# PEER's first products as 256-column products throughout, with gate sums inside a slab and two own waits

**Trace summary.** How to read it: one execution, slowest core, us unless ns; L and a number is a source line. 1 busy time by engine, 2 the same in 40 slices (tenths; PEclk the granted TensorE clock), 3 DMA queues, 4 the chain that set the end, 5 groups by cost and what they waited for, 6 DMA issues and landing times. The chain is left out here.

```text
span 2070.9 us, 37858 instructions
## 1 busy us (share of the span) xinstructions
PE 2037.1 (98%) x13979; PEld 1891.7 (91%) x13979; DVE 1578.8 (76%) x3004; ACT 1257.3 (61%) x2727; POOL 1129.0 (55%) x614
## 2 busy tenths in 40 slices
PE   9899999999999999999999999999999999999999
PEld 8789998888999999877999888899999988997888
DVE  8658966677699999665797677769999978467676
ACT  6455467777566666554546777766666655555443
POOL 2237877777677874003788777768777515000000
PEclk9999999999999999999999999999999999999999
DMA  5145656555799999554565555578999966335554
GB/s 174 51 158 167 197 188 189 178 182 183 254 342 367 363 345 333 151 161 131 163 200 188 184 183 182 184 250 312 378 360 357 339 198 199 110 123 173 187 190 152
DMA packets 151095, 451.78 MB, mean 218 GB/s; under 512 B 20720, under 2 KB 25584, under 8 KB 150912
## 3 DMA queue, kind: packets, MB, share of 16 engines
q1 hardware_dynamic: 127936, 381.64, 55.6%
q0 software_dynamic: 22688, 67.72, 8.6%
q10 hardware_dynamic: 288, 0.01, 0.0%
HBM read 439.14 MB, written 9.44 MB: 217 GB/s over the span
## 5 line engine op out<-in xcount | busy, mean ns | idle before, releaser
L252 ACT ACTIVATE hi<-raw 128x1024 fp32r<-128x1024 f32 (+2 forms) x705 | 738.7, 1048 | 424.0 <-PE bank L1584 113.2
L261 POOL TENSOR_TENSOR lo<-raw,hi 128x1024 fp32r<-128x1024 f32 x266 | 638.8, 2411 | 174.3 <-ACT hi L252 172.8
L261 DVE TENSOR_TENSOR lo<-raw,hi 128x1024 fp32r<-128x1024 f32 (+2 forms) x439 | 531.5, 1214 | 178.9 <-ACT hi L252 177.9
L1619 PE MATMUL bank<-pe_middle,hi 128*128 128x384 f32 x2048 | 410.7, 341 | 1.0 <-DVE pe_hidden L1968 0.8
L1619 PEld LDWEIGHTS bank<-pe_middle,hi 128*128 128x128 f32 x2048 | 348.5, 189 | 2.1 <-DVE pe_hidden L1968 1.5
L1570 PE MATMUL bank<-xx,hi 128*128 128x512 f32 x1176 | 301.4, 395 | 0.0
L1584 PEld LDWEIGHTS bank<-xx,lo 128*128 128x128 f32 x2048 | 271.4, 189 | 13.3
L1584 PE MATMUL bank<-xx,lo 128*128 128x256 f32 x2048 | 282.4, 281 | 0.0
L1624 PE MATMUL bank<-pe_middle,lo 128*128 128x192 f32 x2048 | 267.1, 271 | 0.0
L1624 PEld LDWEIGHTS bank<-pe_middle,lo 128*128 128x128 f32 x2048 | 265.5, 191 | 0.0
L1570 PEld LDWEIGHTS bank<-xx,hi 128*128 128x128 f32 x1176 | 217.5, 188 | 40.6
(11 more groups left out here) (449 smaller groups left out, 3377.9 us busy)
## 6 DMA issues: line engine op xcount, KB each, us to landing
raw<-in_peer_u SPq DMA_DIRECT2D x256, 512.0 KB, 3.5
raw<-in_peer_v SPq DMA_DIRECT2D x256, 512.0 KB, 5.9
raw<-in_w_gate_up SPq DMA_DIRECT2D x44, 512.0 KB, 4.0
raw<-in_w_in SPq DMA_DIRECT2D x34, 512.0 KB, 4.4
raw<-in_gla_w_in SPq DMA_DIRECT2D x24, 512.0 KB, 3.9
raw<-in_w_down SPq DMA_DIRECT2D x22, 512.0 KB, 4.3
raw<-in_w_query SPq DMA_DIRECT2D x16, 512.0 KB, 3.6
pe_aside<-pe_stage SPq DMA_DIRECT2D x32, 256.0 KB, 4.3
```

Of the source, the lines that this page charges most:

```text
L252: act.activation(k.hi[:, n % RING, at_hi:at_hi + x * e], k.raw[:, n % RAW, 0:x * e], ACT.Copy).then_inc(k.hi_done, 1)
L261: eng.tensor_tensor(k.lo[:, n % RING, at_lo:at_lo + x * e], k.raw[:, n % RAW, 0:x * e], k.hi[:, n % RING, at_hi:at_hi + x * e].bitcast(F32 ...
L1619: pe.matmul(k.bank[V_BANK[c]][:, 0:2 * TD], cols, middle[:, v % MID].rearrange("p s t -> p (s t)"), start=(v == 0), stop=False, skip_group ...
```

**Timings so far.**

| what | before |
|---|---|
| median of 3 runs | 2071.97 us (2070.41 to 2073.83) |
| the profiled execution: time, span | 2072.65 us, 2070.9 us |
| TensorE products busy | 2037.1 us (98% of the span) |
| TensorE weight loads busy | 1891.7 us (91%) |
| VectorE busy | 1578.8 us (76%) |
| ScalarE busy | 1257.3 us (61%) |
| GpSimd busy | 1129.0 us (55%) |
| folds on VectorE (L1960), 168 of them | 115.8 us busy, 689 ns each |
| granted TensorE clock, mean | 0.994 |

**Task.**

```python
def peer_ffn(x, w_query, sub_keys, u_tab, v_tab):
    ...
        q = (xi @ w_query).reshape(B, T, PEER_HEADS, 2, PEER_HALF)
        s = jnp.einsum('bthcd,cnd->bthcn', q, sub_keys).astype(jnp.float32)
        s_top, i_top = lax.top_k(s, PEER_TOPK)
        ...
        gate = jax.nn.softmax(best, axis=-1)
        u = u_tab[idx]
        h = jax.nn.gelu(jnp.einsum('bthkd,btd->bthk', u, xi).astype(jnp.float32), approximate=False)
        w = (gate * h).astype(xi.dtype)
        return jnp.einsum('bthk,bthkd->btd', w, v_tab[idx])
```

**Patch.** All 128 slabs take the form of the first 44: 24 products of 256 columns, with the high part kept at the shifted place (`SKEW`). The fold, its buffer and its semaphore go, and the GELU reads PSUM directly. The gate sums of a slab now stand between its high and its low products, not behind the slab. In slabs 2 and 10 of a layer (`STEPS`), TensorE waits, between the high and the low products, on a semaphore that its own last high x high product raises.

```diff
-            add_slab(k, k.dram["peer_u"][l, i], KD, P, k.lo_pool, (0 if i >= LEAD else SKEW, SKEW))
+            add_slab(k, k.dram["peer_u"][l, i], KD, P, k.lo_pool, (SKEW, SKEW))
...
+STEPS = (2, 10)
...
                     ps = first_ps(i)
                     pe.wait_ge(k.hi_done, u0 + i + 1)
-                    if i >= LEAD:
-                        for c in range(KD - 1):
-                            pe.matmul(k.bank[i % 3][:], hi[:, r, c * P:(c + 1) * P],
-                                      k.xx[:, c].rearrange("p s t -> p (s t)"), start=(c == 0), stop=False,
-                                      skip_group_check=True)
-                    else:
-                        for c in range(KD):
-                            cols = slice(SKEW + c * P, SKEW + (c + 1) * P)
...
-                            pe.matmul(ps, hi[:, r, cols], k.xh[:, c], start=(c == 0), stop=False)
-                            pe.matmul(ps, hi[:, r, cols], k.xl[:, c], start=False, stop=False)
+                    for c in range(KD):
+                        cols = slice(SKEW + c * P, SKEW + (c + 1) * P)
...
+                        last = pe.matmul(ps, hi[:, r, cols], k.xh[:, c], start=(c == 0), stop=False)
+                        if c == KD - 1 and i in STEPS:
+                            last.then_inc(stepped.sem, 1)
+                        pe.matmul(ps, hi[:, r, cols], k.xl[:, c], start=False, stop=False)
+                    for g in PAIR_AT.get(i, ()):
+                        sums(g)
+                    if i in STEPS:
+
+                        pe.wait_ge(stepped.sem, stepped.at(STEPS.index(i) + 1))
                     pe.wait_ge(*k.lo_at[u0 + i])
                     for c in range(KD):
                         cols = slice(SKEW + c * P, SKEW + (c + 1) * P)
-                        last = pe.matmul(ps, lo[:, r, cols], k.xh[:, c], start=False,
-                                         stop=(c == KD - 1 and i < LEAD), skip_group_check=(i >= LEAD))
-                    if i >= LEAD:
-                        last = pe.matmul(k.bank[i % 3][:], hi[:, r, (KD - 1) * P:KD * P],
-                                         k.xx[:, KD - 1].rearrange("p s t -> p (s t)"), start=False, stop=True,
-                                         skip_group_check=True)
+                        last = pe.matmul(ps, lo[:, r, cols], k.xh[:, c], start=False, stop=(c == KD - 1))
                     last.then_inc(k.eaten, 1)
...
                     first(i)
                     if i == TURN:
                         turn_slots()
-                    for g in PAIR_AT.get(i, ()):
-                        sums(g)
...
                     g = grouped(i)
-                    if i >= LEAD:
-                        act.wait_ge(folded.sem, folded.at(i - LEAD + 1))
-                    else:
-                        act.wait_ge(k.eaten, u0 + i + 1)
+                    act.wait_ge(k.eaten, u0 + i + 1)
...
-                def fold(i):
-
-                    dve.wait_ge(k.eaten, u0 + i + 1)
-                    if i >= LEAD + 2:
-                        dve.wait_ge(bent.sem, bent.at(i - 1))
-                    dve.tensor_reduce(whole[:, i % 2], k.bank[i % 3][:].rearrange("p (s t) -> p t s", s=2), AX_X, ALU.add)\
-                       .then_inc(folded.sem, 1)
...
                 for i in range(LEAD, NK):
-                    fold(i)
                     for g in turn_of(i):
```

More of the change, by code:

```diff
@@ L1396, in peer @@
     names = ("q_act", "q_dve", "zeroed", "keyed", "scored", "s_act", "s_dve", "counted", "raised", "powered",
-             "ranked", "turned", "equal", "hotted", "lowered", "summed", "spread", "applied", "bent", "gated", "m_hi", "m_lo", "folded",
-             "placed", "weighed", "mixed", "added", "merged", "halved", "joined", "returned")
+             "ranked", "turned", "equal", "hotted", "lowered", "summed", "spread", "applied", "bent", "gated", "m_hi", "m_lo",
+             "placed", "weighed", "mixed", "added", "merged", "halved", "joined", "returned", "stepped")
     (q_act, q_dve, zeroed, keyed, scored, s_act, s_dve, counted, raised, powered, ranked, turned, equal, hotted,
-     lowered, summed, spread, applied, bent, gated, m_hi, m_lo, folded, placed, weighed, mixed, added, merged, halved, joined,
-     returned) = (k.sig(f"pg_{x}" if x in BOTH else f"pe_{x}") for x in names)
+     lowered, summed, spread, applied, bent, gated, m_hi, m_lo, placed, weighed, mixed, added, merged, halved, joined,
+     returned, stepped) = (k.sig(f"pg_{x}" if x in BOTH else f"pe_{x}") for x in names)
     written = [k.sig(f"pe_written{x}") for x in range(2)]
@@ L1416, in peer @@
         count = k.sb(ctx, "pe_count", [P, NK], I32)
-        whole = k.sb(ctx, "pe_whole", [P, 2, T])
         stage = k.sb(ctx, "pe_stage", [P, 2, STAGED, TS])
@@ L1567, in first @@
                     pe.wait_ge(k.hi_done, u0 + i + 1)
-                    if i >= LEAD:
-                        for c in range(KD - 1):
-                            pe.matmul(k.bank[i % 3][:], hi[:, r, c * P:(c + 1) * P],
-                                      k.xx[:, c].rearrange("p s t -> p (s t)"), start=(c == 0), stop=False,
-                                      skip_group_check=True)
-                    else:
-                        for c in range(KD):
-                            cols = slice(SKEW + c * P, SKEW + (c + 1) * P)
-                            if i == 0:
-                                norm.high_ready(pe, KD + c // 2 * 2 + 2)
-                                norm.low_ready(pe, KD + c // 2 * 2 + 2)
-                            pe.matmul(ps, hi[:, r, cols], k.xh[:, c], start=(c == 0), stop=False)
-                            pe.matmul(ps, hi[:, r, cols], k.xl[:, c], start=False, stop=False)
+                    for c in range(KD):
+                        cols = slice(SKEW + c * P, SKEW + (c + 1) * P)
+                        if i == 0:
+                            norm.high_ready(pe, KD + c // 2 * 2 + 2)
+                            norm.low_ready(pe, KD + c // 2 * 2 + 2)
+                        last = pe.matmul(ps, hi[:, r, cols], k.xh[:, c], start=(c == 0), stop=False)
[6 more added lines that the diff above has]
+                        pe.wait_ge(stepped.sem, stepped.at(STEPS.index(i) + 1))
                     pe.wait_ge(*k.lo_at[u0 + i])
@@ L1745, in bend @@
                     g = grouped(i)
-                    if i >= LEAD:
-                        act.wait_ge(folded.sem, folded.at(i - LEAD + 1))
-                    else:
-                        act.wait_ge(k.eaten, u0 + i + 1)
+                    act.wait_ge(k.eaten, u0 + i + 1)
                     ps, cut = first_ps(i), g * GROUP
-                    made = whole[:, i % 2] if i >= LEAD else ps
                     b = i // STAGED
@@ L1754, in bend @@
                         act.wait_ge(written[b % 2].sem, written[b % 2].at(16 * (b // 2)))
-                    last = act.activation(stage_of(i), made[:, TD:T], ACT.Gelu)
+                    last = act.activation(stage_of(i), ps[:, TD:T], ACT.Gelu)
                     if cut:
-                        last = act.activation(ps[:, 0:cut], made[:, 0:cut], ACT.Gelu)
+                        last = act.activation(ps[:, 0:cut], ps[:, 0:cut], ACT.Gelu)
                     if cut < TD:
-                        last = act.activation(hidden[:, i, cut:], made[:, cut:TD], ACT.Gelu)
+                        last = act.activation(hidden[:, i, cut:], ps[:, cut:TD], ACT.Gelu)
                     last.then_inc(bent.sem, 1)
@@ L2069, in peer @@
     gated.advance(NK - LEAD - 1)
-    folded.advance(NK - LEAD)
+    stepped.advance(len(STEPS))
     for x in (equal, hotted, lowered, summed, spread, applied):
@@ L3211, in ffn @@
     bent_up, folded, middle, m_hi, m_lo, stepped, done, stored = (
-        k.sig(f"pe_{x}" if x in ("bent", "folded", "m_hi", "m_lo") else f"ff_{x}") for x in names)
+        k.sig(f"pe_{x}" if x in ("bent", "folded", "m_hi", "m_lo", "stepped") else f"ff_{x}") for x in names)
     order = ffn_order()
```

**Forecast.** TensorE was taken to bound the two PEER passes. Per layer, early 4.2 plus late 5.0 us, less two waits of 0.25, gave 8.7, 17 in two; less one to two for lost pace: 2056 us, range 2051 to 2067.

**Effect.** New time over old: 1.0042, so close to no change.

The change makes the kernel slower: 2080.84 us (median of 5 runs, 2079.61 to 2081.73) against 2070.97 us for the kernel before on the same chip. The ratio taken from the runs is 1.0042, with a 95% interval of 1.0031 to 1.0054; the two medians alone give 1.0048.

A forecast was written before the change was run, and what follows sets the result against it.

The forecast's parts named there:

- What bounds the kernel: In the two PEER passes TensorE is busy almost without a break, so time is the sum of its products' pitches.
- The two paces: 24 products of 256 columns take 2.83 us a slab in the early PEER slabs, 2.72 us in the GLA stage.
- I expect TensorE to enter the closer pace and keep it mostly: In the PEER slabs, waits and gate sums were to bring TensorE to 2.72 us a slab, mostly kept.
- Some 38 early slabs: Among the first 44 slabs of a layer, some 38 gain 0.11 us each, 4.2 us a layer.
- gate sums would bring or keep the closer pace: In every third or fourth late slab, a gate sum ahead of the low products interrupts the stream, helping reach 2.72 us.
- the 5.0 us a layer forecast for the late slabs: The 84 late slabs gain 0.06 us each by running at 2.72 instead of 2.78 us.
- one pause before products at the closer pace, in slab 0: A 0.22 us stall for VectorE just before eight low products reading 1.07 us, taken as evidence for what waits do.
- The size of a wait: The two own waits, in slabs 2 and 10 of each layer, cost about 0.25 us each.
- The way to the other side: Early pace stays, late slabs lose, waits come on top: kernel ends at 2081 us; slower given chance 0.11.
- Its main term: Each of 84 late slabs loses 0.05 us at 2.83 instead of 2.78 us, 4.2 us a layer.
- may cost a little: Gate sums wanted a microsecond earlier could cost something at the first pair; no size given.

**Why the prediction was wrong.**

I forecast 2056 us, from 2051 to 2067, and faster with a chance of 0.82. It became 2080.84 us, a ratio of 1.0042.

The main cause: TensorE spends the late slabs of both layers (from slab 44 on) at the wider of two paces, and there a slab of 24 products of 256 columns takes 2.83 us where the fused slab of eight products of 512 and eight of 256 took 2.78. With the form alone changed (no own wait, gate sums behind the slab) the stretch from slab 44 to the second products grew from 257.19 to 261.14 us a layer and the kernel ran at 1.0033 times the time of before. Fused late slabs with both own waits kept ran at 0.9996: the loss is in the late slabs.

- What bounds the kernel: right. TensorE's products are busy for 260.9 of the 262.1 us of the late slabs, and VectorE's folds, 115.8 us of work in both layers, left nothing behind in the time.
- The two paces: right, and their sizes too. 24 products take 2.72 or 2.83 us, at a granted clock of 1.00 (the 2.4 GHz level) in both.
- "I expect TensorE to enter the closer pace and keep it mostly" is the step that failed. TensorE's wait on its own product in slab 2 led to the closer pace, in both layers; the wait of slab 10 led out of it. Some 38 early slabs were to gain 4.2 us a layer; seven did, and with the two waits paid the early stretch gained 0.38 us. With the wait of slab 10 taken out, the closer pace lasted to the late slabs and the kernel ran at 1.0011 instead of 1.0042 times the time of before.
- That gate sums would bring or keep the closer pace was read into rows that don't show it. They ended it where it had lasted to the late slabs: with one own wait left, at the second pair in the first layer and at the first pair in the second, and with the sums behind the slab at the first pair in both. After that no slab of the layer came back to 2.72 us. So the 5.0 us a layer forecast for the late slabs became a loss of 4.9.
- The evidence was one pause before products at the closer pace, in slab 0. In the kernel before that pace was gone again behind the score products that follow, and the slabs from there on were 2.83 us apart. The same pause of 0.22 us in the kernel after was followed by the wider pace. One case doesn't show what a pause does.
- The size of a wait was about right for the own waits (0.25 us forecast, 0.2 measured). With a wait added behind each pair of sums (and one own wait) the late slabs did come to the closer pace, but at 0.28 us a wait against 0.32 us gained in three slabs, and the kernel ran at 1.0021 times the time of before.
- Even a pace kept would have given less early: with slabs 3 to 40 at the closer pace TensorE waited 1.23 us at the transposes behind slab 41 for VectorE's ranking of the experts, which had been done 10 us ahead of them in the kernel after. Of 3.5 us a layer that the wait of slab 10 had taken, its removal returned 2.3.
- The way to the other side was named with its time, 2081 us, which is what came. Its main term held: 4.2 us a layer for the late slabs, 3.95 measured with the form alone. That the total fits as well is in part luck: the waits, put at 0.5 us a layer on top, came with a gain of 0.38 in the early slabs, and the place of the sums, which that sum left out, cost 0.9.
- The place of the sums inside the slab costs 0.9 us a layer, mostly a first stall of 0.78 us of TensorE waiting for ScalarE. The forecast had said that it "may cost a little".

What stays open is why a pause flips the pace. The pauses at slabs 2, 10 and 18 are alike in the kernel's text and cost about 0.2 us each, and led from wide to close, from close to wide, and from wide to wide, the same in both layers. Slab 2 alone comes right behind score products, and whether that matters wasn't tried. At gate sums and transposes even the same code differs between the two layers of one execution: with one own wait the closer pace ended at the second pair of sums in one layer and at the first in the other. No run told what decides.

**What to carry to other kernels.**

Where one engine sets the time, read its pace over many successive repeats and list every change of pace with what stood before it; one entry into the better pace says nothing of how it is kept. Compare a new form at the worse pace that it may fall into, not only at the better one: wider products (8 of 512 columns instead of 16 of 256) were less exposed here, 2.78 us a slab against 2.83. Fewer busy microseconds on an engine off the path, like the fold's 689 ns a slab, are no gain to pay for with the engine that sets the end.

**What the runs showed of the hardware.**

A stream of weight loads and 256-column products has two steady paces at the same granted clock of 1.00: 2.72 / 24 = 0.113 us and 2.83 / 24 = 0.118 us from one product to the next. Each can hold for dozens of slabs. In these slabs it changed only behind an own wait, gate sums, score products, transposes or the stall of slab 0, but an interruption doesn't always change it, and a stop isn't needed: in the GLA stage of the kernel before, the stream went from the wider to the closer pace between 858.12 and 863.71 us without idle time, where products with 16 columns of weights follow those with 128. Windows of the kernel after, in slabs at the closer and at the wider pace:

```profile
172.00:188.00 16.00, 16.00 (x144) 16.00 (x143) 15.93 (x114) 8.02 (x18) 15.06 (x7) 1.00 0.64 194
196.00:212.00 16.00, 16.00 (x138) 16.00 (x138) 15.91 (x81) 7.86 (x18) 13.87 (x7) 1.00 0.56 180
```

In equal stretches the profile counts 144 products or 138, and both read as fully busy: the busy share does not tell the paces apart, only starts or counts do.

The Trainium skill, on the page "TensorE: Matmul & The Clock Gate", section "Wait — 56ns, not 53.3ns?", gives the distance of warm products as columns / 2.4 GHz and about 2.5 ns on top, whatever the columns. The gate sums (128 columns, half precision) agree: in the kernel after the 16 of slab 50 start from 308.65 to 309.49 us, 0.84 us for 15 steps, 56 ns each. For 256 columns the rule would make an estimate of 109 ns; neither pace here is that close, and that section gives one pace where this trace shows two.

Short operations of VectorE that begin while GpSimd splits a slab can last until that split is done: seven of the ranking's read 2.4 to 2.6 us with the wait of slab 10 taken out and ended 0.1 to 0.3 us behind a split, where four did so in the kernel after. With TensorE faster the ranking thus ended 8.6 us later (0.8 of them because the layer began later), though no instruction of VectorE or GpSimd differs between the two. No run changed the splits alone, so this is read from the times of the two engines and not shown by an experiment.
